# Two layer norms of a transformer trunk: last units tile by tile, and the sum of squares taken per half

**Profiler page.** The page is one execution under the profiler, slowest core; times in us unless marked ns, Lnnn a source line. Parts: engine busy times, 40 slices in busy tenths (PEclk is TensorE's granted clock), DMA queues, the critical chain, the costliest instruction groups (busy, mean ns, idle before and its releaser), DMA issues.

```text
span 1436.8 us, 19983 instructions
## 1 busy us (share of the span) xinstructions
PE 1417.1 (99%) x7482; PEld 1206.3 (84%) x7482; DVE 1124.5 (78%) x879; ACT 946.6 (66%) x772; POOL 63.6 (4%) x87
## 2 busy tenths in 40 slices
PE   9999999999999999999999999999999999999996
PEld 7988999989888888888888888888888888888885
DVE  6465555446557899988898898898889889889997
ACT  5375444434656677777777687787777768768774
POOL 0011000000001000000000000000000000001000
PEclk9999999999999999999999999999999999999998
DMA  9832655566443899999999999999999999999992
GB/s 362 328 118 88 215 190 182 179 202 234 147 147 115 309 367 380 357 395 395 354 388 394 365 375 394 397 338 396 396 344 395 394 358 380 395 395 341 396 396 87
DMA packets 197117, 445.03 MB, mean 310 GB/s; under 512 B 7216, under 2 KB 30768, under 8 KB 196800
## 3 DMA queue, kind: packets, MB, share of 16 engines
q1 hardware_dynamic: 191856, 425.22, 80.7%
q0 software_dynamic: 4656, 18.45, 3.5%
q10 hardware_dynamic: 544, 0.52, 0.1%
HBM read 438.41 MB, written 5.77 MB: 309 GB/s over the span
## 4 chain that ended last, share of the span: by engine, by line
PE 93%; DVE 4%; ACT 2%; issue 1%; POOL 0%; DMA 0%; DVEq 0%
PE ps L642 29%; PE ps L644 29%; PE ps L643 29%; PE ps L1002 2%; DVE ps L1493 1%; DVE x_tok L1518 1%; DVE x_tok L1504 0%; PE ps L957 0%; ACT w_hi L1100 0%; PE ps L742 0%; DVE w_lo L1372 0%; PE ps L649 0%; DMA ret_qkT<-xT 0%; PE ps L730 0%; PE ps L939 0%
## 5 line engine op out<-in xcount | busy, mean ns | idle before, releaser
L1729 DVE TENSOR_TENSOR w_lo<-raw,w_hi 128x2048 fp32r<-128x2048 f32 x261 | 595.3, 2290 | 85.4 <-ACT w_hi L1272 84.9
L1272 ACT ACTIVATE w_hi<-raw 128x2048 fp32r<-128x2048 f32 x261 | 501.0, 1919 | 168.2 <-PE ps L644 168.2
L642 PE MATMUL ps<-w_hi,g_hi 128*128 128x512 f32 x672 | 266.3, 396 | 0.0
L644 PE MATMUL ps<-w_lo,g_hi 128*128 128x512 f32 x672 | 262.2, 390 | 0.0
L643 PE MATMUL ps<-w_hi,g_lo 128*128 128x512 f32 x672 | 261.8, 390 | 0.0
L1372 DVE TENSOR_TENSOR w_lo<-raw,w_hi 128x2048 fp32r<-128x2048 f32 x67 | 153.3, 2290 | 133.2 <-ACT w_hi L1100 133.2
L1100 ACT ACTIVATE w_hi<-raw 128x2048 fp32r<-128x2048 f32 x67 | 128.2, 1913 | 98.8 <-PE ps L644 91.8
L1729 DVE TENSOR_TENSOR xT_lo<-raw,xT_hi 128x2048 fp32r<-128x2048 f32 x72 | 164.7, 2288 | 12.5 <-ACT xT_hi L1272 12.4
L1272 ACT ACTIVATE xT_hi<-raw 128x2048 fp32r<-128x2048 f32 x72 | 138.1, 1918 | 46.9 <-PE ps L644 46.9
L642 PE MATMUL ps<-xT_hi,w_hi 128*128 128x256 f32 x544 | 154.8, 285 | 1.3 <-DVE xT_lo L1376 1.3
L643 PE MATMUL ps<-xT_hi,w_lo 128*128 128x256 f32 x544 | 153.9, 283 | 0.0
(11 more groups left out here) (283 smaller groups left out, 1887.1 us busy)
## 6 DMA issues: line engine op xcount, KB each, us to landing
raw<-e_gate SPq DMA_DIRECT2D x112, 1024.0 KB, 8.2
raw<-e_up SPq DMA_DIRECT2D x112, 1024.0 KB, 8.5
raw<-e_down SPq DMA_DIRECT2D x112, 1024.0 KB, 8.3
raw<-w_qkv SPq DMA_DIRECT2D x12, 1024.0 KB, 5.1
raw<-w_in SPq DMA_DIRECT2D x11, 1024.0 KB, 18.5
raw<-w_gate SPq DMA_DIRECT2D x11, 1024.0 KB, 5.2
raw<-w_up SPq DMA_DIRECT2D x11, 1024.0 KB, 5.1
raw<-w_down SPq DMA_DIRECT2D x11, 1024.0 KB, 5.0
```

Of the source, the lines that this page charges most:

```text
L642: pe.matmul(o, a_hi, b_hi, start=first, stop=False, skip_group_check=True)
L644: return pe.matmul(o, a_hi, b_lo, start=False, stop=last, skip_group_check=True)
L1272: act.activation(moe_hi(j), raw[:, u % RAW, :], ACT.Copy).then_inc(hi_ready, 1)
L1729: dve.tensor_tensor(moe_lo(j), raw[:, u % RAW, :], moe_hi(j).bitcast(F32), ALU.subtract).then_inc(lo_ready, 1)
```

**Starting point.**

- time, median of 3 runs: 1438.52 us (1438.39 to 1438.54)
- profiled execution: its own time / its span: 1438.61 us / 1436.8 us
- mean granted TensorE clock: 0.997
- TensorE busy: 1417.1 us, 99%
- VectorE busy: 1124.5 us, 78%
- ScalarE busy: 946.6 us, 66%
- chain that ended last, by engine: PE 93%; DVE 4%; ACT 2%; issue 1%

**Reference program.**

```python
def layer_norm(x, g, b):
    mu = jnp.mean(xf, axis=-1, keepdims=True)
    var = jnp.mean(jnp.square(xf - mu), axis=-1, keepdims=True)
    return ((xf - mu) * lax.rsqrt(var + LN_EPS) * g + b)

mix = even_mixer(x, w_in, gn_g, w_out)          # stick-breaking attention and retention, out-projection
x = layer_norm(alpha * x + mix, g1, b1)         # norm 0
ffn = swiglu(x, w_gate, w_up, w_down)
x = layer_norm(alpha * x + ffn, g2, b2)         # norm 1
mix = odd_mixer(x, w_qkv, rel_bias, w_out)      # chunked attention
x = layer_norm(alpha * x + mix, g3, b3)         # norm 2
ffn = moe_swiglu(x, ...)                        # top 2 of 8 experts
x = layer_norm(alpha * x + ffn, g4, b4)         # norm 3
```

**Patch.** In `PLAN_0`, `out 6` (last unit, tile 0) moves ahead of `out 5`, `sb_values 3` directly ahead of it, and the rounding of unit 19 goes into the norm. The down product does its last three units for tile 0 and then for tile 1, and the last unit of a `rows` goes half by half. In norms 0 and 1 the squares are summed per half, both around -2/D times the first half's sum (`shift`); the variance is their sum over D less the squared gap between that and the mean (`offset`). Each tile is centred and scaled in turn, and roundings and rests of the next stage's units go between the tiles. The numbers of spins change. Norms 2 and 3 keep their steps.

```diff
@@ PLAN_0
-    ("out", 5), ("sb_values", 3), ("round", 19),
-    ("out", 6), ("out", 7),
+    ("sb_values", 3), ("out", 6), ("out", 5), ("out", 7),
@@
-SPIN = ((13, 5), (13, 2), (13, 5))
+SPIN = ((7, 3), (6, 3), (13, 5))
@@ rows (tensor)
-                    for kk in range(2):
+                    for v in range(4):
+                        kk, h = (v % 2, v // 2) if last else (v // 2, v % 2)
...
+                        if last and t == 1 and v == 1:
+                            m.then_inc(half_done, 1)
@@ turn_x (tensor)
-                pe.wait_ge(ln_sq_done, TT * (n + 1))
+                pe.wait_ge(ln_sq_done, squares_before[n + 1])
@@ down product (tensor)
-            for k in range(DOWN_UNITS):
+            for k in range(DOWN_UNITS - 3):
                 pe.wait_ge(hT_hi_ready, k + 1)
                 pe.wait_ge(hT_lo_ready, k + 1)
-                rows(U_DOWN + k, 2 * k, (hT_hi, hT_lo), 4, k == 0, k == DOWN_UNITS - 1)
+                rows(U_DOWN + k, 2 * k, (hT_hi, hT_lo), 4, k == 0, False)
+            for t in range(TT):
+                for k in range(DOWN_UNITS - 3, DOWN_UNITS):
...
+                    rows(U_DOWN + k, 2 * k, (hT_hi, hT_lo), 4, False, k == DOWN_UNITS - 1, [t])
@@ norm (scalar)
+                    q = TT * n + t
+                    if n < 2:
+                        if n == 0 and t == 1:
+                            round_unit(U_FF - 2 + SPLIT)
+                        if n == 1 and t == 1:
+                            round_unit(U_QKV - 3 + SPLIT)
+                            round_unit(U_QKV - 2 + SPLIT)
+                        act.wait_ge(ln_shift, 2 * q + 1)
+                        act.activation(bank(b0), v[:, t, 0:512], ACT.Square, bias=shift[:, t:t + 1],
+                                       accum_out=first_sq[:, t:t + 1]).then_inc(ln_sq_done, 1)
+                        act.wait_ge(ln_sq_done, 2 * q + 1)
+                        act.activation(part_var[:, t:t + 1], first_sq[:, t:t + 1], ACT.Identity, scale=1.0 / D,
+                                       bias=eps_col).then_inc(ln_part, 1)
+                        act.wait_ge(ln_shift, 2 * q + 2)
+                        act.wait_ge(ln_res, 2 * q + 2)
+                        act.activation(gap_sq[:, t:t + 1], sums[:, t, 1:2], ACT.Square, scale=1.0 / D,
+                                       bias=part_mean[:, t:t + 1]).then_inc(ln_gap, 1)
+                        act.activation(bank(b0 + 1), v[:, t, 512:D], ACT.Square, bias=shift[:, t:t + 1],
+                                       accum_out=squares[:, t:t + 1]).then_inc(ln_sq_done, 1)
...
+                        act.activation(offset[:, t:t + 1], gap_sq[:, t:t + 1], ACT.Identity, scale=-1.0,
+                                       bias=part_var[:, t:t + 1]).then_inc(ln_off, 1)
+                        act.wait_ge(ln_off, q + 1)
+                        act.wait_ge(ln_sq_done, 2 * q + 2)
+                        act.activation(std[:, t:t + 1], squares[:, t:t + 1], ACT.Sqrt, scale=1.0 / D,
+                                       bias=offset[:, t:t + 1]).then_inc(ln_std, 1)
+                        continue
@@ ahead of norm 1 (scalar, vector)
-            for k in range(DOWN_UNITS - 1):
+            for k in range(DOWN_UNITS - 3):
                 round_unit(U_DOWN + k + SPLIT)
...
-            for k in range(DOWN_UNITS - 2):
+            for k in range(DOWN_UNITS - 3):
                 rest_unit(U_DOWN + k + SPLIT)
@@ norm (vector)
+                def residual(t, h):
+                    if t == 0:
+                        dve.wait_ge(tile0_done, n + 1)
+                    elif h == 0:
+                        dve.wait_ge(half_done, n + 1)
+                    else:
+                        dve.wait_ge(unit_used, (U_FF, U_QKV, U_MOE)[n])
...
+                def first_mean(t):
+                    dve.wait_ge(ln_res, 4 * n + 2 * t + 1)
+                    dve.tensor_scalar(shift[:, t:t + 1], sums[:, t, 0:1], -2.0 / D, None, ALU.mult
+                                      ).then_inc(ln_shift, 1)
+                    dve.tensor_scalar(part_mean[:, t:t + 1], sums[:, t, 0:1], -1.0 / D, None, ALU.mult
+                                      ).then_inc(ln_shift, 1)
...
+                if n < 2:
+                    for t in range(TT):
+                        if n == 1 and t == 1:
+                            rest_unit(U_QKV - 3 + SPLIT)
+                        residual(t, 0)
+                        first_mean(t)
+                        residual(t, 1)
+                        dve.wait_ge(ln_res, 4 * n + 2 * (t + 1))
+                        mean(t)
+                        if t == 0:
+                            dve.wait_ge(aux_landed[2], 32 * (n + 1))
+                        centre(t)
+                        scale(t)
+                    return
```

More of the change, by code:

```diff
@@ L187, in trunk_kernel @@
         small = sb(ctx, "small", [P, 64])
+        halves = sb(ctx, "halves", [P, 6, TT])
         idle = sb(ctx, "idle", [P, P])
@@ L193, in trunk_kernel @@
         spare = small[:, 14:15]
+        shift, part_mean, first_sq, part_var, gap_sq, offset = (halves[:, n, :] for n in range(6))
+        squares_before = (0, 2 * TT, 4 * TT, 5 * TT, 6 * TT)
         st = ExitStack()
@@ L355, in trunk_kernel @@
         tile0_done = sem("tile0_done")
+        half_done = sem("half_done")
+        ln_shift = sem("ln_shift")
+        ln_part = sem("ln_part")
+        ln_gap = sem("ln_gap")
+        ln_off = sem("ln_off")
         ln_sq_done = sem("ln_sq_done")
@@ L695, in rows @@
                 for t in tiles:
-                    for kk in range(2):
+                    for v in range(4):
+                        kk, h = (v % 2, v // 2) if last else (v // 2, v % 2)
                         k = chunk + kk
-                        if a_ready is not None and t == 0:
+                        if a_ready is not None and t == 0 and h == 0:
                             pe.wait_ge(a_ready, k + 1)
                         a = (aT[0][:, k, t * P:(t + 1) * P], aT[1][:, k, t * P:(t + 1) * P])
[L701 to L704, removed]
+                        m = mm3(bank(b0 + 2 * t + h), a,
+                                (hi[:, kk, h * 512:(h + 1) * 512], lo[:, kk, h * 512:(h + 1) * 512]),
+                                first and kk == 0, last and kk == 1)
+                        if last and t == 1 and v == 1:
+                            m.then_inc(half_done, 1)
                     if last and t == 0:
@@ L855, in _ @@
                     m.then_inc(unit_used, 1)
-            for k in range(DOWN_UNITS):
+            for k in range(DOWN_UNITS - 3):
                 pe.wait_ge(hT_hi_ready, k + 1)
                 pe.wait_ge(hT_lo_ready, k + 1)
-                rows(U_DOWN + k, 2 * k, (hT_hi, hT_lo), 4, k == 0, k == DOWN_UNITS - 1)
+                rows(U_DOWN + k, 2 * k, (hT_hi, hT_lo), 4, k == 0, False)
+            for t in range(TT):
+                for k in range(DOWN_UNITS - 3, DOWN_UNITS):
+                    pe.wait_ge(hT_hi_ready, k + 1)
+                    pe.wait_ge(hT_lo_ready, k + 1)
+                    rows(U_DOWN + k, 2 * k, (hT_hi, hT_lo), 4, False, k == DOWN_UNITS - 1, [t])
             turn_x(1, 0)
@@ L1182, in norm @@
                 for t in range(TT):
-                    act.wait_ge(ln_mean, TT * n + t + 1)
+                    q = TT * n + t
[17 more added lines that the diff above has]
+                                       accum_out=squares[:, t:t + 1]).then_inc(ln_sq_done, 1)
+                        act.wait_ge(ln_part, q + 1)
+                        act.wait_ge(ln_gap, q + 1)
+                        act.activation(offset[:, t:t + 1], gap_sq[:, t:t + 1], ACT.Identity, scale=-1.0,
[5 more added lines that the diff above has]
+                        continue
@@ L1184, in norm @@
+                    act.wait_ge(ln_mean, q + 1)
                     act.activation(ps[:, b0:b0 + 2, :], two(v[:, t, :]), ACT.Square,
                                    bias=neg_mean[:, t:t + 1], accum_out=squares[:, t:t + 1]).then_inc(ln_sq_done, 1)
-                    act.wait_ge(ln_sq_done, TT * n + t + 1)
+                    act.wait_ge(ln_sq_done, squares_before[n] + t + 1)
                     act.activation(std[:, t:t + 1], squares[:, t:t + 1], ACT.Sqrt, scale=1.0 / D,
@@ L1506, in scale @@
                                                  ).then_inc(ln_done, 1)
-                for t in range(TT):
[L1509 to L1520, removed]
+                def residual(t, h):
[5 more added lines that the diff above has]
+                        dve.wait_ge(unit_used, (U_FF, U_QKV, U_MOE)[n])
+                    r = v[:, t, h * 512:(h + 1) * 512]
+                    if n == 0 and t == 0 and h == 0:
+                        dve.wait_ge(aux_landed[0], 16)
+                    dve.scalar_tensor_tensor(out=r, in0=r, scalar=ALPHA, in1=bank(b0 + 2 * t + h),
+                                             op0=ALU.mult, op1=ALU.add,
```

(13 more changed lines are left out.)

**Outcome.** The kernel now needs 1.7% more time.

The changed kernel takes 1462.88 us, median of 4 runs (1462.85 to 1464.39), against 1438.53 us before: a ratio of 1.0169, 95% interval 1.0157 to 1.0182. It is 24.35 us slower. The profiled execution took 1462.85 us, with a span of 1460.8 us; the mean granted clock is 0.998.

The account below looks back on a forecast made before the run. TensorE was taken to bound the kernel, busy 99% of the span; 1438.5 us less 1.3 us (Norm 1) and 0.3 us (Norm 0) gave 1436.9 us, range 1435.2 to 1438.6 us.

Parts of the forecast that it names:

- Norm 2 and the expert stage keep their work, and only shift: Behind the two changed norms: the third norm and the expert stage keep their work and only move in time; no term.
- Norm 1: Tail behind the units ending at 330.03: ScalarE's longer chain becomes the limit, last scale at about +3.4 us; gain 1.3 us.
- Norm 0: Tail 1.2 to 1.7 us shorter, less 1.0 us of new idle ahead of the units' end; net gain about 0.3 us.
- Norm 2: The third norm was to keep its work and only shift in time, with no gain or loss of its own.
- The sum for the norms: Gains of 1.3 us and 0.3 us in the two changed norms, taken off 1438.5 us to give 1436.9 us.
- a lower granted clock behind fewer spins: Part of the strongest way to end slower: next stage starts at a lower clock; about 1440 us with longer ScalarE chain and stall.

**Why the prediction was wrong.**

The cause of the slowdown is the place of the new tensor, not what it is used for. The change allocates a small tensor of 48 bytes per partition in the middle of the on-chip memory. All tensors behind it start 64 bytes later, among them the stationary operands of the experts' products (those that are loaded into TensorE first), while the streamed weights, which then move past them, lie ahead of it and stay. A product of 512 columns then takes 233 ns from start to start in place of 227. The expert stage has 4032 of them and became 24.35 us longer (978.41 us from its first product to the last placing product, 954.06 us before), which is 6.0 ns for each. The dense down product's 264 became 1.7 us longer (61.60 us for 59.87 us). This was shown both ways: with the small tensor given 512 bytes and nothing else altered the changed kernel took 1437.4 us, and with nothing but 64 unused bytes added in the same place the kernel before took 1464.4 us. With the 64 bytes put ahead of the streamed weights, so that both operands moved alike, it took 1438.3 us.

The step that failed is "Norm 2 and the expert stage keep their work, and only shift". They keep their instructions, but the addresses of the expert stage's stationary operands change, and with them the price of every product of 512 columns there: 233 ns for 227. The full diff has the new allocation in its first lines; the sum put no term on it.

- Norm 1 was predicted to gain 1.3 us, with ScalarE's split chain in place of VectorE as the limit. With the small tensor given 512 bytes its tail (from the end of the last unit to the next stage's first product) went from 7.47 to 6.04 us, a gain of 1.43 us, and VectorE did wait 0.37 us for ScalarE's root. The last scale started 3.25 us behind the units' end, where 3.4 had been summed. Mechanism and size held.
- Norm 0 was predicted as a tail 1.2 to 1.7 us shorter less 1.0 us of new idle ahead of it. Measured in the same kernel: 1.20 us less 0.80 us, a net gain of 0.40 us for the 0.3 forecast. TensorE did wait for the last mask of GpSimd, 0.66 us.
- Norm 2 was said to be untouched. The half-by-half order of a last unit holds for its out-projection too, and cost 0.28 us there, as a product group that waits for VectorE now comes earlier.
- The sum for the norms, -1.6 us, stands in the traces: from the first out-projection product to the last product of the expert stage, the changed kernel with 512 bytes for the small tensor took 1.54 us less than the kernel before. The timed medians give 1.15 us less, with an interval of the ratio that still reaches 1.0001, so the times of that pair alone don't secure a gain of this size. With the operands misplaced alike in both, 1462.9 us stand against 1464.4 us, again 1.5 us less.
- The way to end slower that was named, a lower granted clock behind fewer spins, did not come about: the granted clock was 1.00 from 140 to 160 us and from 337 to 360 us, behind the two norms, and in the stretches read from the expert stage.

That both placements work and differ only in time fits the Trainium skill, page "SBUF — State Buffer", section "Operand start alignment": an operand may start at any multiple of its element size, and the page adds that this is about legality, not speed. The runs here agree, and put 24 us on the second half of that sentence.

The page "TensorE: Matmul & The Clock Gate" of the Trainium skill, section "Back-to-back issue gap", has N / 2.4 + 2.5 ns for isolated products at the full clock, about 216 ns for 512 columns, and about 131 ns for products of 512 columns in a sustained stream with weight loads. The expert products, which are such a stream, took 227 ns here and 233 ns in the misplaced case. Both stand above both figures, and the measurement decides.

**What to carry to other kernels.**

Where a new tensor is allocated is part of the change: put small scratch behind the large operands, or give it a multiple of 256 bytes, so that stationary and moving operands keep their places relative to each other. Here 512 bytes in place of 48 took the whole loss away, and 256 added bytes cost nothing. When a stage whose instructions are the same takes longer in every product, at an unchanged clock, compare the mean time of one by operand name: what lies ahead of the new allocation is unchanged and what lies behind it isn't. A gain of 1.5 us in two norms is small beside a term of 6 ns that 4,300 products share.

**What the runs showed of the hardware.**

- The pace of a product of 512 columns depends on where its stationary operand starts relative to the moving one: 227 ns where both starts agree within 256 bytes, 233 ns where they differ by 64 bytes, and 232 ns where they differ by 128 (in these cases the stationary one always started at a multiple of 256, and no run separates the two). Shifting both by 64 bytes left 227 ns. The load of the stationary operand itself showed 188 ns in all these cases. Steps at which ScalarE and VectorE were both idle took the same 233 ns.
- A difference of starts isn't always a loss. The router's 23 steps of 256 columns, whose stationary operand was shifted by the same 64 bytes, took 117.6 ns on average in the changed kernel, and 121.0 and 121.2 ns in two other kernels with the same shift, against 122.5 to 122.7 ns in four kernels in which both operands agree. Whether the 1632 products of the projections, which have that form, would gain from a shift wasn't tried.
- Why the starts matter, and what differences of less than 64 bytes do, stays open; no run here tells what in the memory or in TensorE the two reads meet at.
- At the start of the kernel the pace can differ though the instructions are the same. In the profiled execution of the changed kernel with 512 bytes for the small tensor, TensorE was idle for 1.84 us before its first product. The granted clock of the first 10 us was 0.89; products between 8.1 and 11.1 us stepped at 0.43 us, the pace of the level of 1.2 GHz, and 1.6 us were lost. With 48 bytes for it TensorE was idle for 1.29 us there, the clock was 1.00, and nothing was lost. The idle time alone doesn't settle it: the kernel before with 128 bytes added was idle for 1.02 us and yet its first products stepped at 0.43 us. The two levels are those that the Trainium skill names in "TensorE: Matmul & The Clock Gate", section "What's actually happening".
